# Last block of a streaming encoder step: counting rounds of the top-k search shared between ScalarE and VectorE, selection moved up by five products

## The chip, the cores and the metric

The kernel runs on the 8 cores of one Trainium2 chip as one launch; each core runs its own program, and the time is that of the slowest core in device microseconds. Each core has TensorE (PE), VectorE (DVE), ScalarE (ACT), GpSimd (POOL), and SyncE (SP), which issues the loads. The engines run their own queues in order and meet at semaphores.

## The reference, cut to what matters

A two-layer trunk. In each layer every query token scores all admissible keys with an indexer, keeps the best k, and attends to these alone; beside it a retention group runs, and both are mixed by an output projection.

```python
rel = relu(einsum('bqhd,bsd->bqhs', qi, k_idx_all) * IDX_SCALE)
score = einsum('bqhs,bqh->bqs', rel, wi * IDX_HEAD_SCALE)
score = where(admissible, score, -inf)
_, idx = top_k(score, k_sel)              # 256 of up to 1024 keys
...
probs = softmax(logits of the selected keys)
out = einsum('bqgrk,bqkgd->bqgrd', probs, v_g)
...
h = h + concat(attn * silu(a_gate), ret * silu(r_gate)) @ w_out
h = h + sigmoid(rms_norm(h) @ ple_gate) * (p @ ple_proj)
```

## The kernel before

The prompt's 1024 tokens are eight tiles of 128. Every core projects the keys of all tiles that its own queries may see, and owns some blocks of 64 queries. Cores 0 and 3 own the two halves of the last tile, with 1024 keys; core 1 owns the tile before (896 keys) and core 4 the one before that (768 keys). In the second layer a core with one own tile runs the last block, the `if solo:` part of `program`, and there one list, `order`, sets what every engine does: each engine walks the list and emits its own part of each step. So the place of a step in the list is its place in all queues.

The list is made of **atoms**, mostly a quarter of a 128-token product: `("PJ", name, q)`, six matmuls of 128x512, for the retention keys `rk0..rk7` and values `rv0..rv7` of each tile (the `ag`, `rq` and `rg` products, of the own queries alone, are shorter). Beside them stand:

- `W n`: weight piece n is split into a high and a low f16 part. ScalarE makes the high part (L374); the low part is VectorE's for odd n (L381) and GpSimd's for even n (two instructions, L388 and L390). Five staging buffers go round: piece n + 5 is loaded when piece n has its low part.
- `DEC i`: VectorE multiplies tile i's retention keys by decays (L1788), GpSimd rotates them (five instructions, L1656 to L1661), and `U i` on TensorE (L1980) adds their outer product with the values to the state. `RVC i` is ScalarE's copy of the values (L1586).
- `ROUND n`, n = 0 to 30: the search for the 256th largest score, one bit per round. ScalarE takes the sign of all keys against a bound and sums the signs (L1578); VectorE decides the bit and makes the next bound (L1763, L1765). Rounds 0 to 14 look at the high halves of the score words as int16; then `REBASE` (L1768 to L1771) puts the low halves into `score`, and rounds 15 to 30 look at that. `FOUND` (L1775) ends the search.
- `SEL 0` to `SEL 6`: VectorE marks the selected keys (L1249 to L1263).
- `QK h`: the logits of head h (L2048) go to the one PSUM buffer of their ring; VectorE adds the selection's mask and takes the maximum (L1836), which frees that buffer. So `QK 1` waits until the selection is done and `QK 0` is drained. `EXP`, `P` and `V` are softmax, transposes and products with the values, with the atoms that are left strewn between them.
- `TQ`, `TK`, `INNER`, `INB`, `O`, `M1`: the own tile's retention. `O` needs `ST 6`, VectorE's copy of the state behind `U 6`; `U 7` waits for the buffer that `M1` frees, which comes behind `O`, a square, a sum and a power on four engines.

Two numbers pace the search along the atoms: the list holds 74 atoms, the last round is due at atom `SEARCHED`, the last selection step at atom `CHOSEN`:

```python
while used_atoms < CHOSEN:
    next_atom()
    rounds_to(BITS * used_atoms // SEARCHED)
    if used_atoms > SEARCHED:
        k = SELECT * (used_atoms - SEARCHED - 1) // (CHOSEN - SEARCHED)
        order += [("SEL", x) for x in range(k, SELECT * (used_atoms - SEARCHED) // (CHOSEN - SEARCHED))]
```

Of the kernel before, what the change touches and what calls it, by code (L numbers as in the profile page):

```python
# [63 lines left out]
HIGH_BITS, LOW_BITS = 15, 16  # L64
# [104 lines left out]
def program(nc, I, O, core, tiles, own_last, rows_half, PS, lasting, sets, spills):  # L169

    f32, bf16, f16, i32 = mybir.dt.float32, mybir.dt.bfloat16, mybir.dt.float16, mybir.dt.int32
# [37 lines left out]
    with ExitStack() as ctx:  # L209
# [262 lines left out]
        for layer in range(DEPTH):  # L472
# [794 lines left out]
            if solo:  # L1267
# [21 lines left out]
                TURNS = W // HD  # L1289
                kv_of = lambda h: h * KV // TURNS  # L1290
                score = SC[:, SCORE_AT[t]:SCORE_AT[t] + L]
                key_groups = [range(a, min(a + 4, n_all)) for a in range(0, n_all, 4)]
                n_groups = len(key_groups)
                logits = lambda h: KIT[:, SEQ * (h % 3):SEQ * (h % 3) + L]
# [59 lines left out]
                def after(n, *steps):  # L1354
                    following.setdefault(len(atoms) - 1 + n, []).extend(steps)
# [5 lines left out]
                for name in names:  # L1361
                    for q in range(2 if name == "rk1" else 0, 4):
                        atom(("PJ", name, q))
                    i = int(name[2:] or 0)
                    if name[:2] == "rk":
                        atoms[-1].append(("DEC", i))
                    elif name[:2] == "rv":
                        atoms[-1].append(("RVC", i))
                        if i < last_tile:
                            after(2 if i < newest else 1, ("U", i))  # L1370
                            if i == newest:
                                after(1, ("ST", i))
                                after(2, ("XIN",), ("PIN",))
                        else:
                            after(2, ("TK",), ("TKC",))
                            after(4, ("INNER",))
                            after(5, ("INB",))
                    elif name == "ag":
                        atoms[-1].append(("AGT",))
                        after(1, ("AGM",))  # L1380
                    elif name == "rq":
                        atoms[-1].append(("DEC", "q"))
                        after(4, ("TQ",))
                        after(5, ("TQC",))
# [10 lines left out]
                assert not following  # L1395
                KEPT = 3

                SEARCHED, CHOSEN = len(atoms) * 50 // 73, len(atoms) * 58 // 73
                PACE = len(atoms) - 6
                used_atoms = 0  # L1400

# [83 lines left out]
                with nc.Block() as block:  # L1485
# [38 lines left out]
                    def _(act):  # L1524
# [11 lines left out]
                        for what in order:  # L1536
# [33 lines left out]
                            elif kind == "ROUND":  # L1570
# [4 lines left out]
                                    act.wait_ge(B("rebase"), 3)  # L1575
                                else:
                                    act.wait_ge(B("bound"), 2 * n)
                                nc.scalar.activation(SIGNS[:, 0:L], word_halves(t, 1) if n < HIGH_BITS else score, ACT.Sign, bias=bound(0),  # L1578
                                                     accum_out=tally(0)).then_inc(B("tally"), 1)
                            elif kind == "RVC":  # L1580
                                i = what[1]
# [124 lines left out]
                    def _(dve):  # L1706
# [6 lines left out]
                        for what in order:  # L1713
# [38 lines left out]
                                    dve.wait_ge(B("scored"), TURNS + 1)  # L1752
                            elif kind == "RANKS":
                                search_ranks(dve, S("sc"))
                                nc.vector.tensor_scalar(limit(0), rank[:, 0:1], -2.0, -float(L), ALU.mult, ALU.add)
                                nc.vector.memset(bound(0), 0.5 - (1 << (HIGH_BITS - 1)))
                            elif kind == "SIGNS":
                                search_signs(dve)
                            elif kind == "ROUND":
                                n = what[1]  # L1760
                                bit = 1 << ((HIGH_BITS if n < HIGH_BITS else BITS) - 1 - n)
                                dve.wait_ge(B("tally"), n + 1)
                                nc.vector.tensor_scalar(move(0), tally(0), limit(0), float(bit), ALU.is_lt, ALU.mult).then_inc(B("bound"), 1)  # L1763
                                dve.wait_ge(B("bound"), 2 * n + 1)
                                nc.vector.tensor_scalar(bound(0), move(0), bound(0), -float(bit >> 1), ALU.add, ALU.add).then_inc(B("bound"), 1)  # L1765
                            elif kind == "REBASE":
                                dve.wait_ge(B("bound"), 2 * HIGH_BITS)
                                nc.vector.tensor_scalar(MARKS[:, 0:L], word_halves(t, 1), bound(0), -0.5, ALU.add, ALU.add).then_inc(B("rebase"), 1)  # L1768
                                dve.wait_ge(B("rebase"), 1)
                                nc.vector.scalar_tensor_tensor(score, MARKS[:, 0:L], 65536.0, word_halves(t, 0), ALU.mult, ALU.add).then_inc(B("rebase"), 1)  # L1770
                                nc.vector.memset(bound(0), 0.5 - (1 << (LOW_BITS - 1))).then_inc(B("rebase"), 1)  # L1771
                                dve.wait_ge(B("rebase"), 3)
                            elif kind == "FOUND":
                                dve.wait_ge(B("bound"), 2 * BITS)
                                nc.vector.tensor_scalar(cand[:, 0:1].bitcast(f32), bound(0), -1.0, 0.5, ALU.mult, ALU.add).then_inc(B("rebase"), 1)  # L1775
# [1744 lines left out]
```

## Time and profile before

| | us |
|---|---|
| median of 3 runs (1023.4 to 1026.16) | 1023.78 |
| the profiled execution's own time | 1028.55 |
| span of its slowest core, 3 | 1027.1 |
| span of core 0, the other half of the last tile | 1017.2 |
| spans of cores 1 and 4 (896 and 768 keys) | 951.2 and 842.9 |
| first and last sign pass of the search on core 3 | 876.1 and 948.9 |

The page is that of core 3. Times in the rows count from the start of its span. TensorE is busy 88% of the span, VectorE 68%, ScalarE 52%, GpSimd 39%; what matters here is the last 150 us alone, in which four engines are all close to busy.

### The profile page before, as it was taken

The numbers are of one execution on the slowest core, as the hardware profiler recorded it, in microseconds if no ns is written. First come the engines' busy times: TensorE is split into PE (matmuls) and PEld (weight loads), VectorE is DVE, ScalarE is ACT, GpSimd is POOL, SyncE is SP. The second block draws the span as 40 slices with busy tenths as digits, with TensorE's granted clock in tenths as the row PEclk, the third lists the DMA queues.
The fourth block names the chain that finished last, engine by engine and source line by source line (L and its number), as shares of the span: only waits on it lengthen the run. The fifth ranks groups of instructions, "written<-read, shape, count | busy, mean of one in ns | idle before, by whom it ended". The sixth has DMA issues, their size and how long they took to land. (4 is left out here: it accounts for less than half of the span.)

```text
span 1027.1 us, 16462 instructions; the slowest of 8 cores (39.6 to 1027.1 us)
## 1 busy us (share of the span) xinstructions
PE 901.3 (88%) x5902; PEld 513.3 (50%) x5902; DVE 702.2 (68%) x1452; ACT 530.1 (52%) x1019; POOL 398.3 (39%) x562
## 2 busy tenths in 40 slices
PE   2868988999899999986999999989799978979785
PEld 1543433444455555553666665654455553544355
DVE  2784897776998787865888888552456665555761
ACT  4654784885133433323777666541443445778341
POOL 1770002632244444432533332210433445798740
PEclk9999999899999999996999999999899999989898
DMA  6532212341100000103343242222743313434310
GB/s 229 133 101 66 69 35 82 124 163 43 42 21 11 22 11 15 47 1 125 121 131 99 94 133 88 99 89 81 239 129 118 114 47 95 143 104 144 113 41 15
DMA packets 54289, 91.84 MB, mean 89 GB/s; under 512 B 9520, under 2 KB 20016, under 8 KB 54192
## 3 DMA queue, kind: packets, MB, share of 16 engines
q1 hardware_dynamic: 53776, 90.55, 27.5%
q8 instruction: 51, 0.84, 0.3%
q14 instruction: 46, 0.38, 0.1%
q10 hardware_dynamic: 416, 0.09, 0.0%
HBM read 74.02 MB, written 16.52 MB: 88 GB/s over the span
## 5 line engine op out<-in xcount | busy, mean ns | idle before, releaser
L402 PE MATMUL PS<-W,H 128*128 128x512 f16 (+1 forms) x2256 | 498.2, 377 | 10.2 <-DVE U L2699 3.3
L402 PEld LDWEIGHTS PS<-W,H 128*128 128x128 f16 x2256 | 219.5, 99 | 245.4 <-issue 7.3
L374 ACT ACTIVATE W<-U,cols 128x512 f16<-128x512 f32 (+1 forms) x160 | 108.4, 707 | 15.5 <-DMA U<-w_chunks 11.2
L1225 DVE TENSOR_SCALAR_CACHE_REDUCE KIT<-SC,cand,rank 128x384 bf16<-128x384 f32 (+1 forms) x124 | 107.8, 870 | 3.1
L388 POOL TENSOR_SCALAR U<-U,cols 128x512 f32<-128x512 f32 (+1 forms) x76 | 64.8, 852 | 96.9 <-ACT W L374 96.5
L390 POOL TENSOR_TENSOR W<-U,W 128x512 f16<-128x512 f32 x76 | 94.4, 1242 | 6.3
L381 DVE SCALAR_TENSOR_TENSOR W<-U,cols,W 128x512 f16<-128x512 f32 (+1 forms) x92 | 78.8, 874 | 22.4 <-ACT W L374 21.6
L1897 PE MATMUL PS<-W,H 128*128 128x512 f16 x384 | 88.3, 385 | 3.4 <-DVE U L1806 1.7
L3176 ACT ACTIVATE U<-PS 128x512 f16<-128x512 f32 (+3 forms) x96 | 46.1, 487 | 48.9 <-PE PS L3346 48.6
L1148 ACT ACTIVATE KIT<-SC,st 128x896 bf16<-128x896 f32 (+3 forms) x62 | 67.6, 1090 | 5.5 <-POOL st L1159 3.5
L3297 DVE SCALAR_TENSOR_TENSOR U<-PS,U 128x512 f16<-128x512 f32 (+3 forms) x96 | 52.7, 552 | 25.1 <-ACT U L3176 24.8
L1897 PEld LDWEIGHTS PS<-W,H 128*128 128x128 f16 x384 | 37.5, 99 | 49.8 <-issue 6.7
L2653 POOL TENSOR_TENSOR U<-U,cosT 128x1024 f32<-128x1024 f32 x8 | 18.8, 2355 | 89.4 <-DVE U L2699 89.4
L3139 ACT ACTIVATE KIT<-KIT,st 128x128 f32<-128x128 f32 (+7 forms) x64 | 49.4, 771 | 6.9 <-DVE st L3228 6.7
L3220 DVE CUSTOM_DVE_ANT_0 KIT<-PS,SC 128x128 f32<-128x128 f32 (+7 forms) x64 | 47.9, 748 | 5.4 <-PE PS L3335 5.4
L3346 PE MATMUL PS<-ident,KIT 128*128 128x128 f32 x288 | 50.1, 284 | 1.4 <-ACT KIT L3139 1.4
L3335 PE MATMUL PS<-KP,U 128*128 128x512 f16 (+3 forms) x192 | 45.4, 350 | 6.0 <-DVE st L3220 4.0
L2614 ACT ACTIVATE U<-PS 128x512 f32<-128x512 f32 x8 | 4.8, 597 | 84.0 <-PE PS L402 84.0
L454 DVE SCALAR_TENSOR_TENSOR H<-PS,H 128x512 f16<-128x512 f32 x64 | 42.2, 684 | 7.5 <-ACT H L448 7.3
L3362 PEld LDWEIGHTS PS<-V,U 128*128 128x128 f16 x864 | 38.4, 99 | 11.8 <-DVE U L3297 4.0
L3362 PE MATMUL PS<-V,U 128*128 128x64 f16 x864 | 41.7, 194 | 2.8 <-DVE U L3297 2.8
L3346 PEld LDWEIGHTS PS<-ident,KIT 128*128 128x128 f32 x288 | 36.4, 145 | 13.0 <-ACT KIT L3139 2.3
(315 smaller groups left out, 1440.9 us busy)
## 6 DMA issues: line engine op xcount, KB each, us to landing
U<-w_chunks SPq DMA_DIRECT2D x176, 256.0 KB, 3.1
U<-x_prompt SPq DMA_DIRECT2D x16, 512.0 KB, 4.5
p_spill<-U SPq DMA_DIRECT2D x8, 512.0 KB, 4.6
h_spill<-U SPq DMA_DIRECT2D x8, 512.0 KB, 2.6
U<-h_spill SPq DMA_DIRECT2D x8, 512.0 KB, 4.4
KIT<-p_spill SPq DMA_DIRECT2D x8, 512.0 KB, 5.3
U<-w_kvi SPq DMA_DIRECT2D x16, 164.0 KB, 4.1
q_spill<-U SPq DMA_DIRECT2D x8, 256.0 KB, 3.1
```

Source lines behind the costliest of these rows:

```text
L374: nc.scalar.activation(hi, stage, ACT.Copy, scale=gain).then_inc(S("whi"), 1)
L381: nc.vector.scalar_tensor_tensor(lo, stage, gain, hi, ALU.mult, ALU.subtract).then_inc(S("wlo"), 1)
L388: nc.gpsimd.tensor_scalar(stage, stage, gain, 0.0, ALU.mult, ALU.add).then_inc(S("wscaled"), 1)
L390: nc.gpsimd.tensor_tensor(lo, stage, hi, ALU.subtract).then_inc(S("wlo_pool"), 1)
L402: last = nc.tensor.matmul(b.ap[0:r, 0:w], H16[:, x, k, here], slot[:, y, k, 0:w], start=k == 0 and x + y == 0, stop=k == KT - 1 and x == 1)
L1148: nc.scalar.activation(SIGNS[:, 0:length(t)], source(k), ACT.Sign, bias=bound(k), accum_out=tally(k)).then_inc(S("tally"), 1)
L1225: nc.vector.tensor_scalar(MARKS[:, 0:length(t)], tile_scores(j), cand[:, j:j + 1].bitcast(f32), rank[:, j:j + 1], ALU.is_ge, ALU.add, accu ...
L1897: last = nc.tensor.matmul(b.ap, H16[:, x, k, here], slot[:, y, k, :], start=starts and k == ks[0] and x + y == 0, stop=stops and k == ks[- ...
L3139: nc.scalar.activation(lg, lg, ACT.Exp, bias=NM[:, g % 4:g % 4 + 1], accum_out=DEN[:, 8 * (i % 2) + h:8 * (i % 2) + h + 1]).then_inc(S("pr ...
L3297: nc.vector.scalar_tensor_tensor(lo, src, P_SCALE, hi, ALU.mult, ALU.subtract).then_inc(b.freed, 1)
L3346: last = nc.tensor.transpose(b.ap[0:k, j * P:j * P + P], logits(g)[:, kt * P:kt * P + k], ident[:])
L3362: last = nc.tensor.matmul(o.ap[:, out], PT[m % 3][0:k, 512 * x + j * P:512 * x + j * P + P], V16[0:k, kt, y, at], start=kt == 0 and x + y ...
```

## The change

One counting round is shared. ScalarE signs the first three quarters of the keys (768 of 1024) and VectorE counts the last quarter with a compare that also adds the limit; both start from the same threshold. VectorE then makes the raised threshold, compares the two counts, and lowers the threshold where too few keys lie above it. A round of VectorE has four steps where it had two. The pace changes too: `SEARCHED` goes from 50 to 46 of 73 parts of the list, `CHOSEN` from 58 to 53, so with 74 atoms the last round stands after atom 46 in place of 50 and `QK 0` after atom 53 in place of 58; the `INB` step follows `INNER` at once. The cores 0, 3, 1 and 4 all run this code.

```diff
+                BY_SIGNS = L * 3 // 4
+                threshold, raised, too_few = bound(0), bound(1), move(0)
...
-                            after(4, ("INNER",))
-                            after(5, ("INB",))
+                            after(4, ("INNER",), ("INB",))
...
-                SEARCHED, CHOSEN = len(atoms) * 50 // 73, len(atoms) * 58 // 73
+                SEARCHED, CHOSEN = len(atoms) * 46 // 73, len(atoms) * 53 // 73
...
-                                nc.scalar.activation(SIGNS[:, 0:L], word_halves(t, 1) if n < HIGH_BITS else score, ACT.Sign, bias=bound(0),
+                                keys = word_halves(t, 1) if n < HIGH_BITS else score
+                                nc.scalar.activation(SIGNS[:, 0:BY_SIGNS], keys[:, 0:BY_SIGNS], ACT.Sign, bias=threshold, scale=-1.0,
                                                      accum_out=tally(0)).then_inc(B("tally"), 1)
...
+                                if n == 0:
+                                    dve.wait_ge(S("sc"), 8)
+                                elif n != HIGH_BITS:
+                                    dve.wait_ge(B("bound"), 2 * n)
+                                nc.vector.tensor_scalar(MARKS[:, 0:L - BY_SIGNS], keys[:, BY_SIGNS:L], threshold, limit(0), ALU.is_ge, ALU.add,
+                                                        accum_out=lost[:, 0:1]).then_inc(B("pass"), 1)
+                                nc.vector.tensor_scalar(raised, threshold, float(bit >> 1) if bit > 1 else 0.0, None, ALU.add).then_inc(B("pass"), 1)
                                 dve.wait_ge(B("tally"), n + 1)
-                                nc.vector.tensor_scalar(move(0), tally(0), limit(0), float(bit), ALU.is_lt, ALU.mult).then_inc(B("bound"), 1)
+                                dve.wait_ge(B("pass"), 2 * n + 2)
+                                nc.vector.tensor_scalar(too_few, tally(0), 0.5, lost[:, 0:1], ALU.mult, ALU.is_gt).then_inc(B("bound"), 1)
                                 dve.wait_ge(B("bound"), 2 * n + 1)
-                                nc.vector.tensor_scalar(bound(0), move(0), bound(0), -float(bit >> 1), ALU.add, ALU.add).then_inc(B("bound"), 1)
+                                nc.vector.scalar_tensor_tensor(threshold, too_few, -float(bit), raised, ALU.mult, ALU.add).then_inc(B("bound"), 1)
```

The rest of the diff keeps the new sign of the threshold (ranks, rebase, found).

Three places show what the new list does to the queues of core 3. First VectorE, two rounds in the middle of the high bits; L1763 and L1765 are the two steps of a round before, L381 is the low part of a weight piece, L1788 a decay product.

```order
L381 SCALAR_TENSOR_TENSOR W_3<-U,cols,W_3 128x512
L1763 TENSOR_SCALAR st<-st 128x1
L1765 TENSOR_SCALAR st<-st 128x1
L1788 TENSOR_TENSOR U<-PS,U 128x256
L1763 TENSOR_SCALAR st<-st 128x1
```

The same place now; L1769 is the compare on 256 keys, L1771 the raised threshold, L1774 and L1776 the decision and the new threshold.

```order
L381 SCALAR_TENSOR_TENSOR W_3<-U,cols,W_3 128x512
L1769 TENSOR_SCALAR KIT,lost<-SC,st 128x256
L1771 TENSOR_SCALAR st<-st 128x1
L1774 TENSOR_SCALAR st<-st,lost 128x1
L1776 SCALAR_TENSOR_TENSOR st<-st 128x1
L1799 TENSOR_TENSOR U<-PS,U 128x256
```

Where a weight piece stands ahead of a round, the compare now stands behind that piece in VectorE's queue; before, only the decision did, which waits for ScalarE anyway.

Second, VectorE at the rebase (L1768 to L1771 before, L1779 to L1782 now), with the decay product of tile 3 (128x512). Before:

```order
L1765 TENSOR_SCALAR st<-st 128x1
L1788 TENSOR_TENSOR U<-PS,U 128x512
L1768 TENSOR_SCALAR KIT<-SC,st 128x1024
L1770 SCALAR_TENSOR_TENSOR SC<-KIT,SC 128x1024
L1771 MEMSET st 128x1
```

And now:

```order
L381 SCALAR_TENSOR_TENSOR W_3<-U,W_3 128x512
L1779 TENSOR_SCALAR KIT<-SC,st 128x1024
L1781 SCALAR_TENSOR_TENSOR SC<-KIT,SC 128x1024
L1782 MEMSET st 128x1
L1769 TENSOR_SCALAR KIT,lost<-SC,st 128x256
L1771 TENSOR_SCALAR st<-st 128x1
L1774 TENSOR_SCALAR st<-st,lost 128x1
L1776 SCALAR_TENSOR_TENSOR st<-st 128x1
L1799 TENSOR_TENSOR U<-PS,U 128x512
```

The decay product of tile 3 has moved from ahead of the rebase to behind it and behind a whole round; the weight piece ahead of that product (26, GpSimd's) stands behind that round on ScalarE too.

Third, TensorE from `U 5` (L1980 before, L1991 now) to the logits (L2048, L2059); L1897 and L1908 are the products of six matmuls each. Before:

```order
L1980 MATMUL PS<-U 128x128 x4
L1897 MATMUL PS<-W_3,H_3 128x512 x36
L2048 MATMUL PS<-KP_3,U 128x512 x4
L1897 MATMUL PS<-W_3,H_3 128x512 x6
L2048 MATMUL PS<-KP_3,U 128x512 x4
```

And now:

```order
L1991 MATMUL PS<-U 128x128 x4
L1908 MATMUL PS<-W_3,H_3 128x512 x6
L2059 MATMUL PS<-KP_3,U 128x512 x4
L1908 MATMUL PS<-W_3,H_3 128x512 x6
L2059 MATMUL PS<-KP_3,U 128x512 x4
```

Five products of six matmuls have moved from ahead of `QK 0` to behind `QK 1`.

## Rows read from the trace of the kernel before

**Rows 1.** Busy time by stretch (core 3): search, then selection, then after the wait.

```profile
core 3: us, PE busy (x) PEld busy (x) DVE busy (x) ACT busy (x) POOL busy (x), PEclk, DMA share, GB/s
876.07:950.95 74.88, 66.55 (x412) 35.75 (x411) 39.47 (x94) 62.26 (x108) 62.35 (x67) 0.95 0.40 127
951.12:967.18 16.06, 9.71 (x46) 4.21 (x43) 15.27 (x15) 4.55 (x7) 13.42 (x9) 0.89 0.29 96
968.47:990.62 22.15, 20.90 (x154) 12.52 (x155) 10.89 (x20) 11.93 (x21) 12.08 (x14) 0.88 0.27 87
```

**Rows 2.** Timeline of TensorE: start, duration, engine, line; idle time before in brackets.

```profile
925.30 13.46 PE L1897 MATMUL PS<-W,H 128*128 128x512 f16 x60
...
959.38 1.46 PE L1897 MATMUL PS<-W,H 128*128 128x512 f16 x6
968.47 1.89 PE L2048 MATMUL PS<-KP,U 128*128 128x512 f16 x4 [7.63 <-DVE st L1836]
```

**Rows 3.** Timeline of ScalarE, core 3: a round with nothing between (1024 keys).

```profile
891.98 1.14 ACT L1578 ACTIVATE KIT<-SC,st 128x1024 bf16<-128x1024 int16 x1
...
893.74 1.15 ACT L1578 ACTIVATE KIT<-SC,st 128x1024 bf16<-128x1024 int16 x1 [0.53 <-DVE st L1765]
```

**Rows 4.** The same on core 4, whose rounds have 768 keys.

```profile
694.51 0.92 ACT L1578 ACTIVATE KIT<-SC,st 128x768 bf16<-128x768 int16 x1
...
696.05 0.93 ACT L1578 ACTIVATE KIT<-SC,st 128x768 bf16<-128x768 int16 x1
```

**Rows 5.** Groups by line and shape: VectorE's compares of layer one, and single-column steps.

```profile
L1225 DVE TENSOR_SCALAR_CACHE_REDUCE KIT<-SC,cand,rank 128x512 bf16<-128x512 f32 x31 | 24.9, 802 | 0.7
L1225 DVE TENSOR_SCALAR_CACHE_REDUCE KIT<-SC,cand,rank 128x384 bf16<-128x384 f32 x31 | 20.7, 669 | 0.8
...
L3228 DVE TENSOR_SCALAR st<-st 128x1 f32<-128x1 f32 x64 | 9.8, 154 | 2.2
```

**Rows 6.** The same view from 870 to 952 us: VectorE's low parts of weight pieces.

```profile
L381 DVE SCALAR_TENSOR_TENSOR W<-U,cols,W 128x512 f16<-128x512 f32 x14 | 14.1, 1007 | 13.7 <-ACT W L374 12.9
```

**Rows 7.** Timeline: a round behind an odd weight piece, and piece 42.

```profile
886.99 0.72 ACT L374 ACTIVATE W<-U,cols 128x512 f16<-128x512 f32 x1 [2.71 <-DMA U<-w_chunks]
887.74 0.96 DVE L381 SCALAR_TENSOR_TENSOR W<-U,cols,W 128x512 f16<-128x512 f32 x1 [2.97 <-ACT W L374]
888.88 0.21 DVE L1763 TENSOR_SCALAR st<-st 128x1 f32<-128x1 f32 x1 [0.18 <-ACT KIT L1578]
...
941.95 0.72 ACT L374 ACTIVATE W<-U,cols 128x512 f16<-128x512 f32 x1 [0.43 <-DMA U<-w_chunks]
```

**Rows 8.** Timeline: tile 3's decay product and the start of its rotation.

```profile
912.13 0.68 DVE L1788 TENSOR_TENSOR U<-PS,U 128x512 f32<-128x512 f32 x1
...
916.42 1.27 POOL L1656 TENSOR_TENSOR U<-U,cosT 128x512 f32<-128x512 f32 x1
```

**Rows 9.** Timeline of VectorE from the end of the search to the first logits.

```profile
950.93 0.15 DVE L1775 TENSOR_SCALAR cand<-st 128x1 f32<-128x1 f32 x1
...
953.55 1.66 DVE L381 SCALAR_TENSOR_TENSOR H<-U,cols,H 128x512 f16<-128x512 f32 x1 [0.68 <-ACT H L374]
...
956.34 0.68 DVE L1788 TENSOR_TENSOR U<-PS,decay 128x512 f32<-128x512 f32 x1
...
967.18 1.23 DVE L1836 CUSTOM_DVE_ANT_0 KIT<-PS,SC 128x1024 f32<-128x1024 f32 x1
```

**Rows 10.** Timeline around the last products and the last two outer products.

```profile
987.09 2.75 PE L1897 MATMUL PS<-W,H 128*128 128x512 f16 x12
...
989.88 0.60 ACT L1586 ACTIVATE U<-PS 128x512 f32<-128x512 f32 x1 [1.73 <-PE PS L1897]
...
990.62 1.13 PE L1980 MATMUL PS<-U 128*128 128x128 f32 x8
...
992.39 0.68 DVE L1794 COPY ST<-PS 128x512 f32<-128x512 f32 x1
...
996.84 1.26 PE L1980 MATMUL PS<-U 128*128 128x128 f32 x8 [2.09 <-DVE U L1821]
```

More of the change, by code:

```diff
@@ L1754, in _ @@
                                 search_ranks(dve, S("sc"))
-                                nc.vector.tensor_scalar(limit(0), rank[:, 0:1], -2.0, -float(L), ALU.mult, ALU.add)
-                                nc.vector.memset(bound(0), 0.5 - (1 << (HIGH_BITS - 1)))
+                                nc.vector.tensor_scalar(limit(0), rank[:, 0:1], 1.0, 0.5 * BY_SIGNS, ALU.mult, ALU.add)
+                                nc.vector.memset(threshold, float(1 << (HIGH_BITS - 1)) - 0.5)
                             elif kind == "SIGNS":
@@ L1761, in _ @@
                                 bit = 1 << ((HIGH_BITS if n < HIGH_BITS else BITS) - 1 - n)
+                                keys = word_halves(t, 1) if n < HIGH_BITS else score
+                                if n == 0:
[4 more added lines that the diff above has]
+                                                        accum_out=lost[:, 0:1]).then_inc(B("pass"), 1)
@@ L1764, in _ @@
                                 dve.wait_ge(B("bound"), 2 * n + 1)
-                                nc.vector.tensor_scalar(bound(0), move(0), bound(0), -float(bit >> 1), ALU.add, ALU.add).then_inc(B("bound"), 1)
+                                nc.vector.scalar_tensor_tensor(threshold, too_few, -float(bit), raised, ALU.mult, ALU.add).then_inc(B("bound"), 1)
                             elif kind == "REBASE":
                                 dve.wait_ge(B("bound"), 2 * HIGH_BITS)
-                                nc.vector.tensor_scalar(MARKS[:, 0:L], word_halves(t, 1), bound(0), -0.5, ALU.add, ALU.add).then_inc(B("rebase"), 1)
+                                nc.vector.tensor_scalar(MARKS[:, 0:L], word_halves(t, 1), threshold, 0.5, ALU.subtract, ALU.subtract).then_inc(B("rebase"), 1)
@@ L1769, in _ @@
                                 dve.wait_ge(B("rebase"), 1)
                                 nc.vector.scalar_tensor_tensor(score, MARKS[:, 0:L], 65536.0, word_halves(t, 0), ALU.mult, ALU.add).then_inc(B("rebase"), 1)
-                                nc.vector.memset(bound(0), 0.5 - (1 << (LOW_BITS - 1))).then_inc(B("rebase"), 1)
+                                nc.vector.memset(threshold, float(1 << (LOW_BITS - 1)) - 0.5).then_inc(B("rebase"), 1)
                                 dve.wait_ge(B("rebase"), 3)
@@ L1774, in _ @@
                                 dve.wait_ge(B("bound"), 2 * BITS)
-                                nc.vector.tensor_scalar(cand[:, 0:1].bitcast(f32), bound(0), -1.0, 0.5, ALU.mult, ALU.add).then_inc(B("rebase"), 1)
+                                nc.vector.tensor_scalar(cand[:, 0:1].bitcast(f32), threshold, 1.0, 0.5, ALU.mult, ALU.add).then_inc(B("rebase"), 1)
                                 dve.wait_ge(B("rebase"), 4)
```

## The prediction, made before the changed kernel ran

> **What bounds it now.** I read the spans of the cores first: core 3 ends last, core 0 ten microseconds before it (1027.1 and 1017.2 us in the table) with the same program on the other half of the tile, so core 3 alone sets the time and its last block is what the change touches. Then the waits of TensorE in that block, and the longest of them is one wait of 7.63 us: the second logits product stands in the queue until VectorE has finished the selection and drained the first [rows 2]. So the end of the kernel is "end of the selection, plus what is left behind it", and the table by stretches says what that is. In the search (74.88 us) TensorE, ScalarE and GpSimd are busy 66.55, 62.26 and 62.35 us and VectorE only 39.47; in the selection VectorE is busy 15.27 of 16.06 us; behind the wait TensorE is busy 20.90 of 22.15 us [rows 1]. The reader is to see the last figure above all: behind the selection there is almost no idle time on TensorE, so a product that is moved there is paid for in full.
>
> **The round itself.** With nothing between two rounds, one costs 893.74 - 891.98 = 1.76 us with 1024 keys [rows 3]. Core 4 already signs 768 keys, and there it costs 696.05 - 694.51 = 1.54 us [rows 4]. So sharing gives 0.21 us a round on ScalarE, a quarter of the keys for an eighth of the time, if VectorE's quarter is hidden.
>
> The compare on 256 keys doesn't occur before. The same form took 0.802 us for 512 elements and 0.669 us for 384 [rows 5], 0.133 us for 128; one step further down is 0.54 us. The raised threshold is a single-column step, 0.15 us [rows 5]. Together 0.7 us, against ScalarE's pass with its sum, about 1.0 us (1.54 less the 0.53 us that ScalarE idles for the decision [rows 3]). So a round whose compare starts with the sign pass hides it.
>
> Here the Trainium skill speaks against the split, and more mildly than the rows. "Perfetto Trace Analysis", section "Optimizing Scalar/DVE Operations", says that every operation of these engines carries a fixed data-access cost, so that larger operations pay and smaller ones don't; its figure for VectorE on SBUF is about 60 ns. An estimate from that page and the 0.96 GHz of "VectorE: DVE Perf Modes", section "Specifications", would be 256 cycles and 0.06 us, 0.33 us for the compare in place of 0.54, and the forecast below would come out some 2 us lower. The rows of this kernel decide, and they show twice that fixed cost and more.
>
> **Where the compare does not hide.** VectorE's queue is in order, and a compare behind the low part of a weight piece starts when that is done. Before, ScalarE begins piece 13 at 886.99, VectorE's low part starts 0.75 us later, and the decision falls at 888.88, 1.89 us after the piece began [rows 7]. Now the decision needs 0.75, then the low part (1.007 us on the mean of 14 [rows 6]), then the 0.7 us of compare and raised threshold: 2.46 us. Instead of gaining 0.21 us, such a round loses 0.57 us. In the new list 14 of the 31 compares stand right behind a low part; in four of these an even piece stands between on ScalarE and covers it; one more stands behind the gate's product, which itself comes behind a low part. That leaves 11. A loss is hidden in part where ScalarE has pieces to split before its next sign pass. I take 0.35 us, more than half of 0.57, since most of these rounds are followed by one piece at most.
>
> Sum for the search: 20 rounds x 0.21 = 4.2 us gained; 11 x 0.35 = 3.9 us lost; and three pieces (about 0.62 us each on ScalarE's queue) and one copy of values (0.5 us) that stood between the rounds stand behind them now, 2.3 us gained. The search ends 2.6 us sooner.
>
> The bounds. At best nothing lags, but round 30 stands behind piece 42, whose data ScalarE waited for until 941.95 [rows 7]; with its 0.72 us and a round of 1.54 us the search can't end before 944.2, against 950.93 [rows 9]: 6.7 us. At worst all 11 lose 0.57 us (6.3), and the five rounds behind a decay product lose another 0.3 us each (0.6 + 0.7 against the 1.0 us of the signs): 4.2 - 6.3 - 1.5 + 2.3 = 1.3 us later.
>
> A second price lies in the rebase: tile 3's decay product was done at 912.13, ahead of it, and the rotation began at 916.42 when GpSimd came free [rows 8]. It now stands behind the rebase and one more round, and ScalarE splits piece 26 behind that round, so GpSimd runs dry and the rotation comes about 2 us later. TensorE's `U 3` then waits longer; at this point that costs nothing, because TensorE waits at `QK 1` anyway. It counts only if the selection were early.
>
> **The selection.** From 950.93 to the first mask at 967.18 it takes 16.25 us. In it VectorE waits 0.68 us for piece 47 and makes tile 7's decay product, 0.6 us of its queue (0.68 us less the overlap) [rows 9]. Three low parts stand in it before and three now; the decay product goes behind the first logits, and piece 47 now comes at the end of the steps, when it has landed. Gain 1.3 us. So the wait of TensorE ends 2.6 + 1.3 = 3.9 us sooner.
>
> **What is left behind it.** TensorE reaches `QK 0` five products sooner and does them after `QK 1` instead. 60 matmuls take 13.46 us [rows 2], so six take 1.35 us less the seam, 1.33 us, and five products 6.7 us, in a stretch without idle time to take them up. The slow start behind the wait (1.89 us for four matmuls [rows 2]) is in both kernels, as the wait stays near 7 us. At the end two more things change places. The last values' product now has `U 6` right behind it; `U 6` waits for ScalarE's copy, which began at 989.88, 0.04 us after the product's end, and takes 0.60 us [rows 10]: 0.7 us of idle time where a pair of transposes and products with values stood (0.8 us, 989.84 to 990.62), which is now done earlier. One further pair stands before `U 6` instead of behind it: 0.8 us. Against that, VectorE's state copy, which waited for a low part until 992.39, comes about 0.45 us sooner after `U 6`, and the chain from there to `U 7` at 996.84 with it. Together about 1.0 us. `INB` next to `INNER` costs nothing: it delays tile 6's decay product by some 0.5 us, and the rotation of about 5 us has the four last products (5.3 us) and two pairs to hide behind.
>
> Sum: - 3.9 + 6.7 + 1.0 = 3.8 us longer. In general the time changes by 6.4 us less the gain of the search: from - 0.3 us (gain 6.7) to + 7.7 us (loss 1.3). The profiled execution's 1028.55 us would become 1032.35. That execution lies 4.8 us over the median of the runs; the median would go from 1023.78 to 1027.6 us.
>
> **The rivals.**
> *The compares hide everywhere.* For it: VectorE is idle half of the search [rows 1]. Against it: the queue order above. The search would end at 944.2, and the time is that of before less 0.3: 1023.5 us.
> *The search runs away from its covers: faster.* For a clear gain the search has to end over 9.5 us sooner, before 941.4, so piece 42 has to come some 3 us earlier, and that only when GpSimd and TensorE gain too: TensorE idles 8.3 us in the search [rows 1], in part for products that VectorE gates behind a round. If 4 us of that come back, the search ends 10 us sooner and the time is 1023.78 + 6.4 - 10 = 1020.2 us. Against it: the decay product of tile 3 comes later, not sooner.
> *Everything behind VectorE comes late.* The low parts that meet a rotation take 1.2 us and more, the rounds all lose their 0.57 us, and later decay products delay the pieces: the bound above, 1031.5 us.
>
> **The numbers.** About 0.3% (3.1 us) can be told from no change here. Forecast (search 0.5 to 5 us sooner, time + 1.4 to + 5.9): 0.55, of which 0.36 is slower by more than 0.3% and 0.19 is not. Compares hidden: 0.22, of which 0.20 is no change and 0.02 a gain, where pieces come a little sooner besides. Faster: 0.08. All late: 0.15, slower. Faster in sum 0.10, same 0.39, slower 0.51. The range goes from 1022.0 (under the second case, whose own gains it takes in) to 1031.5 (the worst bound).
>
> **What would show it.** Right: sign passes near 0.93 us; compares near 0.54 us; in rounds behind an odd piece the decision about 2.4 us after ScalarE began the piece; the end of the search near 948; the selection near 15 us; TensorE's wait at the second logits again 6 to 9 us; 28 to 32 us from it to `U 6` (22.15 now). Wrong: if that wait has gone, the search was faster than I think and the five products are paid by time that was idle; if the compares take 0.35 us, most lags vanish.

## The result, and the profile after

The changed kernel is slower: 1030.93 us median of 5 runs (1028.18 to 1033.13) against 1024.59 us for the kernel before in the same session; ratio 1.0054, 95% interval 1.0031 to 1.0076, that is 5.5 us (3.2 to 7.8). In the profiled execution (1033.13 us) and in one other of the five (1031.62 us) core 0 ran at a lower clock than usual (0.935 and 0.938) and ended last; the rows below are of core 3 (span 1025.3 us), whose clock was as before (0.966 and 0.961).

The stages of the last block, core 3. Each column is the difference of two rows of the same timelines: first sign pass to the end of the search (`FOUND`), to the first drain (`QK 0` on VectorE), second logits product `QK 1` to `U 6`, `U 6` to `U 7`, and `U 7` to the end of the span. From drain to `QK 1` it is 1.29 us in both.

| us | search | selection | QK 1 to U 6 | U 6 to U 7 | U 7 to end | block |
|---|---|---|---|---|---|---|
| before | 74.86 | 16.25 | 22.15 | 6.22 | 30.26 | 151.03 |
| after | 72.44 | 15.06 | 29.69 | 6.28 | 29.25 | 154.01 |
| forecast of the difference | -2.6 | -1.3 | +8.2 | -0.45 | 0 | +3.8 |
| difference | -2.42 | -1.19 | +7.54 | +0.06 | -1.01 | +2.98 |

The same three stretches as [rows 1], of the changed kernel: length, then busy time of each engine, and TensorE's granted clock.

```profile
core 3: us, PE busy (x) PEld busy (x) DVE busy (x) ACT busy (x) POOL busy (x), PEclk, DMA share, GB/s
871.29:943.73 72.44, 63.33 (x395) 33.76 (x394) 58.79 (x185) 54.46 (x105) 57.01 (x61) 0.95 0.41 131
943.73:958.79 15.06, 6.71 (x34) 3.24 (x32) 14.89 (x14) 3.35 (x6) 14.15 (x10) 0.87 0.21 70
960.08:989.77 29.69, 27.85 (x201) 15.89 (x201) 14.01 (x25) 16.10 (x28) 16.14 (x18) 0.91 0.20 65
```

The reader is to see the last line: 7.5 us longer than in [rows 1], with 6.95 us more of TensorE's busy time and still only 1.8 us idle. That is the five products (30 of the 47 additional matmuls), paid in full, and one more pair of transposes and products with values. VectorE's busy time in the search has risen from 39.47 to 58.79 us.

TensorE's timeline of the changed kernel, to set beside [rows 2] and [rows 10]:

```profile
949.65 1.03 PE L2059 MATMUL PS<-KP,U 128*128 128x512 f16 x4
950.51 1.46 PE L1908 MATMUL PS<-W,H 128*128 128x512 f16 x6
960.08 1.89 PE L2059 MATMUL PS<-KP,U 128*128 128x512 f16 x4 [8.11 <-DVE st L1847]
...
989.77 1.13 PE L1991 MATMUL PS<-U 128*128 128x128 f32 x8 [0.78 <-ACT U L1588]
...
996.05 2.05 PE L1991 MATMUL PS<-U 128*128 128x128 f32 x8 [3.18 <-DVE U L1832]
```

The wait at `QK 1` is still there, 8.11 us, and TensorE stands idle in it while five products lie behind it. `U 6` now waits for ScalarE's copy (0.78 us), as forecast.

A round behind an odd piece, to set beside [rows 7] (ScalarE's high part, VectorE's low part, compare, decision):

```profile
882.06 0.72 ACT L374 ACTIVATE W<-U,cols 128x512 f16<-128x512 f32 x1 [1.74 <-DMA U<-w_chunks]
...
882.81 1.21 DVE L381 SCALAR_TENSOR_TENSOR W<-U,cols,W 128x512 f16<-128x512 f32 x1 [1.24 <-ACT W L374]
...
883.94 0.53 DVE L1769 TENSOR_SCALAR_CACHE_REDUCE KIT<-SC,st 128x256 bf16<-128x256 int16 x1
...
884.65 0.21 DVE L1774 TENSOR_SCALAR st<-st,lost 128x1 f32<-128x1 f32 x1
...
885.10 0.94 ACT L1580 ACTIVATE KIT<-SC,st 128x768 bf16<-128x768 int16 x1 [1.40 <-DVE st L1776]
```

The decision falls 884.65 - 882.06 = 2.59 us after the piece began, against 1.89 before, and ScalarE, whose sign pass was long over, waits 1.40 us for it. Over the whole search the waits have changed sides. After, and then before (engine, line, whom it waited for, us in total, times, longest):

```profile
ACT KIT L1580 <- DVE st L1776: 12.2, 16, 1.9
...
DVE st L1774 <- ACT KIT L1580: 5.3, 13, 0.5
```

```profile
DVE st L1763 <- ACT KIT L1578: 23.7, 26, 1.5
...
ACT KIT L1578 <- DVE st L1765: 2.1, 4, 0.5
```

So it is now ScalarE that waits for VectorE, in 16 of the 31 rounds. Its groups between 871 and 955 us (busy time, mean ns of one, idle time before):

```profile
L1776 DVE SCALAR_TENSOR_TENSOR st<-st 128x1 f32<-128x1 f32 x31 | 11.3, 365 | 1.1
L1769 DVE TENSOR_SCALAR_CACHE_REDUCE KIT<-SC,st 128x256 bf16<-128x256 f32 x16 | 8.5, 532 | 0.2
...
L1774 DVE TENSOR_SCALAR st<-st,lost 128x1 f32<-128x1 f32 x31 | 6.6, 214 | 7.3 <-ACT KIT L1580 5.3
L1771 DVE TENSOR_SCALAR st<-st 128x1 f32<-128x1 f32 x31 | 4.5, 146 | 0.0
```

Compare (0.53 us) and raised threshold (0.146) are as forecast. The threshold step `L1776` isn't: the forecast had no term for it, which leaves it at the 0.214 us of the step that it replaces (`L1765`), and it takes 0.365 on the mean.

### The profile page after: what moved, and what is told of

Read it like the earlier page. It is cut to its first block and busy times, and to the rows that moved or that the text cites. A ratio compares the mean times of both kernels' runs of the same rounds, so it can differ in the third digit from the quotient of the medians.

```text
span 1031.4 us, 16578 instructions; the slowest of 8 cores (41.3 to 1031.4 us)
## 1 busy us (share of the span) xinstructions
PE 921.1 (89%) x5902; PEld 519.9 (50%) x5902; DVE 720.3 (70%) x1544; ACT 524.9 (51%) x1019; POOL 398.7 (39%) x562
## 5 line engine op out<-in xcount | busy, mean ns | idle before, releaser
L402 PEld LDWEIGHTS PS<-W,H 128*128 128x128 f16 x2256 | 219.3, 99 | 245.5 <-issue 7.5
L1908 PE MATMUL PS<-W,H 128*128 128x512 f16 x384 | 106.6, 441 | 1.7 <-PEq L860 1.7
L381 DVE SCALAR_TENSOR_TENSOR W<-U,cols,W 128x512 f16<-128x512 f32 (+1 forms) x92 | 76.6, 849 | 21.9 <-ACT W L374 21.9
L1908 PEld LDWEIGHTS PS<-W,H 128*128 128x128 f16 x384 | 41.4, 110 | 58.9 <-issue 58.3
```

What stands on the lines that cost most here:

```text
L381: nc.vector.scalar_tensor_tensor(lo, stage, gain, hi, ALU.mult, ALU.subtract).then_inc(S("wlo"), 1)
L402: last = nc.tensor.matmul(b.ap[0:r, 0:w], H16[:, x, k, here], slot[:, y, k, 0:w], start=k == 0 and x + y == 0, stop=k == KT - 1 and x == 1)
L1908: last = nc.tensor.matmul(b.ap, H16[:, x, k, here], slot[:, y, k, :], start=starts and k == ks[0] and x + y == 0, stop=stops and k == ks[- ...
```

## The experiments

The first theory was that of the forecast: the five products cost most, and sharing gains a little. Its rival: the shared rounds cost by themselves. All stages are of core 3 of one profiled execution, the ratios of 5 rounds against the kernel before on the same chip.

| | ratio, 95% interval | search | selection | QK 1 to U 6 | U 6 to end | block |
|---|---|---|---|---|---|---|
| before | 1 | 74.86 | 16.25 | 22.15 | 36.48 | 151.03 |
| the change | 1.0054 (1.0031 to 1.0076) | 72.44 | 15.06 | 29.69 | 35.53 | 154.01 |
| e1 shared rounds, old pace | 1.0034 (1.0019 to 1.0050) | 79.16 | 14.80 | 21.86 | 37.23 | 154.34 |
| e2 old rounds, new pace | 1.0019 (1.0003 to 1.0036) | 69.43 | 15.26 | 30.08 | 35.17 | 151.23 |
| e3 threshold, one tensor | 1.0043 (1.0026 to 1.0059) | 72.31 | 15.35 | 29.65 | 35.30 | 153.90 |
| e4 shared, logits at 58 | 1.0010 (0.9992 to 1.0029) | 72.42 | 20.63 | 20.68 | 35.96 | 150.97 |
| e5 old rounds, logits at 58 | 0.9986 (0.9964 to 1.0007) | 69.53 | 20.67 | 22.00 | 37.11 | 150.60 |
| e6 compare first | 1.0043 (1.0018 to 1.0069) | 71.85 | 15.07 | 28.52 | 37.57 | 154.30 |
| e7 old rounds, selection over 7, logits at 58 | 0.9971 (0.9948 to 0.9994) | 69.70 | 19.60 | 20.83 | 36.90 | 148.31 |
| e8 as e7, free rounds shared | 0.9959 (0.9933 to 0.9985) | 69.94 | 18.80 | 21.80 | 37.40 | 149.22 |
| e9 products behind `QK 0` | 0.9985 (0.9957 to 1.0013) | 69.69 | 15.27 | 23.69 | 37.54 | 147.48 |
| e10 idle compare | 1.0042 (1.0025 to 1.0060) | 72.05 | 15.28 | 29.73 | 35.31 | 153.66 |
| e11 compare first, one tensor | 1.0062 (1.0031 to 1.0094) | 70.36 | 15.83 | 28.52 | 37.49 | 153.48 |
| e12 as e9, four atoms denser | 1.0002 (0.9975 to 1.0029) | 65.11 | 14.44 | 22.80 | 38.01 | 152.12 |

**The two halves of the change, each alone.** e1, the changed kernel with the old pace:

```diff
-                SEARCHED, CHOSEN = len(atoms) * 46 // 73, len(atoms) * 53 // 73
+                SEARCHED, CHOSEN = len(atoms) * 50 // 73, len(atoms) * 58 // 73
```

> The changed kernel with its sharing kept and the order's pace put back (search over 50 of 73 atoms, first product at 58). The theory (the five products that lost the selection's cover cost most of the loss, and sharing by itself gains little, since the compare stands behind a low part in half of the rounds and the threshold step is longer than it was): the five products run under the wait of TensorE again, first logits product to U 6 about 22 us as before, the search between 1 us longer and 2.5 us shorter than before, the time 2.5 us below to 1 us above the kernel before. The rival that the shared rounds cost by themselves: the time stays where the changed kernel's is, about 5 us above before. The rival of the lower clock of one core: no difference to before but in the clock.

e2, the kernel before with the new pace (and `INNER`, `INB` in one atom as in the change):

```diff
-                SEARCHED, CHOSEN = len(atoms) * 50 // 73, len(atoms) * 58 // 73
+                SEARCHED, CHOSEN = len(atoms) * 46 // 73, len(atoms) * 53 // 73
```

> The kernel before with the new pace alone (search over 46 of 73 atoms, first product at 53; INNER and INB in one atom as in the change), all keys on ScalarE. The theory: the loop's rounds stand denser, the search (first sign to its end) is about as long as before, 74 us to 76 us, the selection about 15 us as in the change, and first logits product to U 6 about 30 us, 7 us longer than before: 4 to 8 us above the kernel before. The rival that the pace is harmless and the shared rounds cost: within 1.5 us of the kernel before.

Neither theory was right. With the sharing alone the search is 4.3 us longer than before, where I had allowed 1 us at most, and the time 3.5 us above. With the pace alone it is 5.4 us shorter, which nearly pays for the five products (+7.9). By the ratios each half costs, 3.5 us (1.9 to 5.1) and 1.9 us (0.3 to 3.7); the sum agrees with the 5.5 us of the change, but within wide intervals. The blocks, of one execution each, are 3.3 and 0.2 us longer, and that of the change 3.0. VectorE's end of the search and TensorE's wait in e2 (its first sign pass began at 874.97, so the search is 944.40 - 874.97):

```profile
944.40 0.15 DVE L1774 TENSOR_SCALAR cand<-st 128x1 f32<-128x1 f32 x1
...
959.66 1.23 DVE L1835 CUSTOM_DVE_ANT_0 KIT<-PS,SC 128x1024 f32<-128x1024 f32 x1
```

```profile
960.95 1.89 PE L2047 MATMUL PS<-KP,U 128*128 128x512 f16 x4 [8.12 <-DVE st L1835]
...
991.03 1.13 PE L1979 MATMUL PS<-U 128*128 128x128 f32 x8 [0.78 <-ACT U L1585]
```

So at one and the same pace the shared rounds make the search 72.44 - 69.43 = 3.0 us longer. Of the 31 rounds, taken from the end of one threshold step to the end of the next, 20 became longer, by 8.0 us in all, and 11 shorter, by 5.0.

**Is it VectorE's work?** e10 is e2 with the compare and the raised threshold in the place that the change gives them, their results unused; all keys are still signed on ScalarE.

```diff
+                                nc.vector.tensor_scalar(MARKS[:, 0:L // 4], keys[:, L * 3 // 4:L], bound(0), limit(0), ALU.is_ge, ALU.add,
+                                                        accum_out=lost[:, 0:1]).then_inc(B("pass"), 1)
+                                nc.vector.tensor_scalar(st[:, 140:141], bound(0), float(bit >> 1) if bit > 1 else 0.0, None, ALU.add).then_inc(B("pass"), 1)
                                 dve.wait_ge(B("tally"), n + 1)
```

> The rounds of before at the pace of the change, all 1024 keys signed on ScalarE, and beside each round VectorE's compare on 256 keys and its raised threshold in the place where the change has them, their results unused: the sharing's cost without its gain. The theory that VectorE's added 0.7 us a round lengthens the search and ScalarE's shorter pass gives little back: search 72 to 76 us against 69.4 us without them, the time 2 to 6 us above the run with the new pace alone. The rival that the shared decision (two results to wait for, the longer threshold step) is what costs: search within 1 us of 69.4 us.

72.05 us, 2.6 more than e2: the 0.7 us on VectorE alone costs nearly all that the sharing costs, and the time goes up with it (1.0042 against 1.0019; the two intervals overlap, so by the times alone it would not be shown). The search of e2, then of e10:

```profile
874.97:944.40 69.43, 59.42 (x391) 31.69 (x389) 37.30 (x91) 59.98 (x105) 56.69 (x60) 1.00 0.41 135
```

```profile
873.64:945.69 72.05, 63.73 (x384) 34.58 (x383) 51.88 (x184) 60.35 (x105) 56.71 (x60) 0.91 0.41 132
```

VectorE's busy time rises by 14.6 us and ScalarE's by 0.4. TensorE's clock was 1.00 in the first and 0.91 in the second, and its busy time is higher for fewer matmuls. Two more runs of the old rounds at this pace, e5 and e9 (below), tell what a lower clock does to the search; e5:

```profile
873.50:943.03 69.53, 60.94 (x383) 33.41 (x382) 37.37 (x91) 59.98 (x105) 56.71 (x60) 0.95 0.42 135
```

At 0.95 the search took 69.53 us in e5 and 69.69 in e9, at most 0.3 us more than at 1.00. So the clock is not what made the change's 72.44 us: at the same 0.95 the shared rounds cost 2.8 to 2.9 us. What 0.91 adds in e10 no run shows by itself.

**Which part of VectorE's work?** e3 writes the threshold step with one tensor operand:

```diff
-                                nc.vector.scalar_tensor_tensor(threshold, too_few, -float(bit), raised, ALU.mult, ALU.add).then_inc(B("bound"), 1)
+                                nc.vector.tensor_scalar(threshold, too_few, -float(bit), raised, ALU.mult, ALU.add).then_inc(B("bound"), 1)
```

> The changed kernel with its threshold step written as a tensor_scalar, the raised threshold handed in as the scalar of the partition, so that one operand alone is a tensor. If the step waits because it takes two tensor operands while GpSimd reads: it is back near 0.21 us from a mean of 0.365, 20 rounds gain up to 3.1 us in the search, and the time is 1.5 to 4 us below the changed kernel, 1 to 4 us above the kernel before. If the step's length has another cause (the chain of the rounds, not the operand): its mean stays above 0.3 us and the time stays within 1 us of the changed kernel's.

The step was as expected, its group now

```profile
L1776 DVE TENSOR_SCALAR st<-st 128x1 f32<-128x1 f32 x31 | 6.6, 214 | 1.1
```

but the search did not follow: 72.31 us, with 4.7 us less in VectorE's threshold steps. The time (1.0043) was not told apart from the change's either, where 1.5 to 4 us less were expected. e6 writes the compare of round n + 1 right behind the threshold of round n, ahead of the low part:

```diff
+                                if n in (0, HIGH_BITS):
+                                    compare(n)
                                 dve.wait_ge(B("tally"), n + 1)
...
+                                if n + 1 not in (HIGH_BITS, BITS):
+                                    compare(n + 1)
```

> The changed kernel with VectorE's compare and raised threshold written right behind the threshold of the round before, ahead of the low part that stands between the rounds. If the place of the compare in VectorE's queue is what lengthens the search: the rounds that take 2.4 to 3.5 us now take 2.2 to 2.8, the search is 69.5 to 71.5 us against 72.4 us, and the time is 1 to 3 us below the changed kernel. If the cause is the work on VectorE as such, wherever it stands: the low parts come 0.7 us later and hold up GpSimd's or TensorE's work instead, the search stays at 72 us or more, and the time within 1 us of the changed kernel.

71.85 us: 0.6 us shorter, between what was expected of the two causes (69.5 to 71.5, or 72 and more). e11 has both edits:

> The shared rounds with the compare ahead of the low part and the threshold step with one tensor operand, both at once; each alone left the search at 71.9 and 72.3 us. If each hid behind the other: search 69 to 71 us, the time 1.5 to 3 us below the changed kernel. If what costs is the work on VectorE beside the low parts, in whatever order: 71 us or more, within 1 us of the changed kernel.

70.36 us, 2.1 us shorter than the change, though the two alone gave 0.1 and 0.6: each delay hid behind the other. So 2.1 of the sharing's 3.0 us lie in the compare's place and in the threshold step. The other 0.9 us stay open. What has grown is ScalarE's wait for weight pieces from memory, in e2 and then in e11:

```profile
ACT W L374 <- DMA U<-w_chunks: 4.3, 3, 2.9
```

```profile
ACT W L374 <- DMA U<-w_chunks: 10.0, 4, 3.1
```

It is 5.7 us longer in e11; that this holds the 0.9 us is argued, not shown. The time missed its expectation (1.0062, not told apart from the change's). In the profiled executions U 6 to the end was 37.5 us in e11 and e6 against 35.5, for a reason of TensorE's clock, told at the end.

**What the sharing could gain.** e4 and e5 have the pace of 46 with the first logits at 58, with shared and with old rounds:

```diff
-                SEARCHED, CHOSEN = len(atoms) * 46 // 73, len(atoms) * 53 // 73
+                SEARCHED, CHOSEN = len(atoms) * 46 // 73, len(atoms) * 58 // 73
```

> The changed kernel with its rounds dense (search over 46 of 73 atoms), but the first logits product at 58 as before, so that twelve products lie between the search's end and it. The theory: the five products are under the selection again, the wait of TensorE at the second logits product falls from about 8 us to 1 to 4 us, first logits product to U 6 is about 22 us as before, and since the search ends about 2 us sooner than before, the time is 1 to 4 us below the kernel before. The rival that the shared rounds cost by themselves: 3 us or more above the kernel before.

> The rounds of before (all keys on ScalarE), search over 46 of 73 atoms, first logits product at 58: the run with shared rounds at this pace, less the sharing. The theory that the sharing itself lengthens the search by 3 us (72.4 us against 69.4 us at the same pace, because the compare stands behind a low part) and the denser rounds alone shorten it by 5: search 69 to 70 us, TensorE's wait at the second logits product 3 to 6 us, first logits product to U 6 about 21 us, the time 2 to 4 us below the run with shared rounds at this pace and 1 to 3 us below the kernel before. The rival that the twelve products under the selection set the end at this pace, whatever the rounds do: the same time as the shared rounds within 1 us.

Search 72.42 and 69.53 us: the same 2.9 us again. The time did not show it as clearly (1.0010 and 0.9986, intervals that overlap), and e4 came out between its theory (1 to 4 us below before) and the rival (3 us or more above). In both the selection is 20.6 us long. There the tile's decay product and five low parts stand among its steps, and VectorE waits for the high part of one of them (4.64 us in e4, 3.00 in e5).

e7 keeps the selection's seven atoms and lets five more follow before `QK 0`; e8 shares rounds there, but only the free ones, those with no low part of VectorE ahead of them (13 of 31; in the other 18 ScalarE signs all 1024 keys):

```diff
-                    if used_atoms > SEARCHED:
+                    if SEARCHED < used_atoms <= SELECTED:
```

> The rounds of before, search over 46 atoms, the steps of the selection over the next 7 as in the change, and the first logits product at 58 as before: the five products stand under the wait that the change left without them. The theory that they cost their full length only because they stand behind the wait: search 69.5 us, selection 15 to 16.5 us, the wait at the second logits product 1 to 4 us, first logits product to U 6 20.5 to 22 us, block 144 to 147 us against 151 us, the time 4 to 7 us below the kernel before. The rival that low parts and products pushed to the selection's end come back as waits behind it: not more than 2 us below the kernel before.

```diff
+                                signed = L if n in whole else BY_SIGNS
+                                nc.scalar.activation(SIGNS[:, 0:signed], keys[:, 0:signed], ACT.Sign, bias=threshold, scale=-1.0,
```

> The order of the run with the selection over 7 atoms and the logits at 58, and rounds shared only where no low part of VectorE stands between them and the round before (there ScalarE signs all 1024 keys); the raised threshold stands right behind the threshold, which is written with one tensor operand. If sharing gains in the free rounds alone: those rounds take 1.50 to 1.56 us against 1.78 us, the search is 66.5 to 68.5 us, and the time 1 to 3 us below the run with all keys on ScalarE. If the arrival of the pieces sets the search, not the free rounds: the search is 69 us or more and the time is the same within 1 us.

In e8 ten of the 13 free rounds are shorter, as expected (1.56 against 1.77 us), 10 x 0.21 = 2.1 us; the other three are 0.06 to 0.16 us longer. The search is not shorter: 69.94 against 69.70 us. Three rounds in which ScalarE waits for a weight piece from memory take it back (6.09 for 5.61 us, 3.28 for 2.87, 3.71 for 2.44). ScalarE's waits in the search of e7, then of e8:

```profile
ACT W L374 <- DMA U<-w_chunks: 4.7, 3, 3.1
```

```profile
ACT W L374 <- DMA U<-w_chunks: 6.9, 3, 3.6
```

The three waits are 2.2 us longer.

So the rival held at this pace: what the free rounds gained went into waiting for the pieces. Both kernels beat the kernel before, by 0.3 and 0.4%, and can't be told from one another. e7 fell short of its 4 to 7 us, for VectorE's drain stands behind the tile's decay product and two low parts:

```profile
958.21 1.64 DVE L1263 TENSOR_SCALAR SC<-SC 128x1024 f32<-128x1024 f32 x1
959.88 0.69 DVE L1787 TENSOR_TENSOR U<-PS,decay 128x512 f32<-128x512 f32 x1
960.49 0.74 DVE L381 SCALAR_TENSOR_TENSOR H<-U,cols,H 128x512 f16<-128x512 f32 x1
962.96 1.31 DVE L381 SCALAR_TENSOR_TENSOR H<-U,cols,H 128x512 f16<-128x512 f32 x1 [1.73 <-ACT H L374]
964.19 1.21 DVE L1835 CUSTOM_DVE_ANT_0 KIT<-PS,SC 128x1024 f32<-128x1024 f32 x1
```

The selection's last step ends at 959.85 and the drain begins 4.3 us later.

**The five products under the wait.** e9 puts them between `QK 0` and `QK 1`, behind the drain; e12 is four atoms denser:

```diff
                 for h in range(3):
                     order.append(("QK", h))
                     next_atom()
+                    while h == 0 and used_atoms < len(atoms) * 58 // 73:
+                        next_atom()
```

> The rounds of before at the pace of the change (search over 46 atoms, selection over 7, first logits product at 53), with the five products written between the first and the second logits product, so that TensorE does them while it would wait for the first drain, and VectorE's drain stands ahead of their low parts. The theory that the five products cost 7 us only for want of idle time behind the wait: search 69.5 us, selection 15.3 us, the wait at the second logits product 1 to 4 us in place of 8, second logits product to U 6 21 to 24 us, block 143 to 146 us, the time 5 to 8 us below the kernel before. The rival that the products wait there for low parts or banks which VectorE frees behind the drain: the second logits product comes 3 us or more later than 961 us, and the time is 1 to 3 us below the kernel before.

> As the run with the five products between the logits products, but four atoms denser: search over 42 of 73 atoms, first logits product at 49, nine products between it and the second. If the pace of the rounds alone sets the search: 66 to 68 us, block 2 to 3 us shorter than in that run, the time 7 to 11 us below the kernel before. If the arrival of the weights sets it: search 69 us or more, and the wait goes over into waits for low parts, the time no lower than in that run.

TensorE in e9, and then in e12:

```profile
948.26 1.03 PE L2049 MATMUL PS<-KP,U 128*128 128x512 f16 x4
949.12 6.64 PE L1898 MATMUL PS<-W,H 128*128 128x512 f16 x30
958.27 1.20 PE L2049 MATMUL PS<-KP,U 128*128 128x512 f16 x4 [2.51 <-DVE st L1837]
...
981.96 1.13 PE L1981 MATMUL PS<-U 128*128 128x128 f32 x8
```

```profile
941.60 1.03 PE L2049 MATMUL PS<-KP,U 128*128 128x512 f16 x4
...
951.23 2.07 PE L1981 MATMUL PS<-U 128*128 128x128 f32 x8 [4.73 <-POOL U L1662]
...
962.39 1.03 PE L2049 MATMUL PS<-KP,U 128*128 128x512 f16 x4
```

In e9 the five products (30 matmuls, 6.64 us) lie where TensorE waited. The wait falls from 8.12 to 2.51 us, and `QK 1` to `U 6` from 30.1 to 23.7: this is the price of their place, shown directly. The block is 3.75 us shorter than in e2; the time (0.9985) is not told apart from before, so the 5 to 8 us were not had. Its twelve runs spread from 1019.7 to 1030.8 us, which leaves the interval wide. In e12 the search is another 4.6 us shorter, more than either expectation, and then TensorE waits 4.73 us for the rotation before `U`, so that `QK 1` comes later than in e9: there the wait changed its place, and nothing was gained.

## Why the prediction was right, and where it was wrong

The sum held, in part by luck: block +3.0 us against +3.8, the median (1030.93 us against the forecast 1027.6) within the range but near its upper end of 1031.5, slower by more than 0.3% as forecast. By the ratio the loss, 5.5 us, was larger than the forecast, and the forecast lies in its interval. Point by point:

- **Core 3 alone sets the time**: so in three of the five runs; in the other two core 0 ended last.
- **The five products** (+6.7 and their end): right. `QK 1` to `U 6` rose by 7.5 us against the forecast 8.2, and e9, where it is 6.4 us shorter than in e2, shows that the place is what costs.
- **The selection** (-1.3): right, -1.2. The wait stayed (8.1 us), as said.
- **The search** (-2.6): right as a sum (-2.4) and wrong in its terms. The failing step is "20 rounds x 0.21 = 4.2 us gained; 11 x 0.35 = 3.9 us lost", which gave the sharing a gain of 0.3 us. It cost 3.0 us at this pace (e2 against the change) and 4.3 at the old one (e1). The gain of a free round is real (0.21 us in ten of 13) and had no effect on the search in e8; and the decision of a round behind an odd piece came later by 0.70 us (2.59 against 1.89 [rows 7]), where I had 0.57 and took 0.35. The 0.13 us above 0.57 are the low part's: the compare began 1.13 us after its start, where the sum had 1.007.
- **The denser rounds** (2.3 us of the -2.6): mis-sized, 5.4 us in e2. I had counted only what ScalarE no longer does in between. But TensorE and GpSimd, busy 66.55 and 62.35 of 74.88 us [rows 1], leave more out: 60.94 and 56.71 in e5, with the same pace as e2 and the clock of before (0.95), 5.6 us less each. That they, and not ScalarE's queue, give the 5.4 us is argued from these rows and from e12, where four more atoms gave 4.6 us; no run parts them. The two errors, 3.3 and 3.1 us, cancelled, and that is luck.
- **The compare**: right. On 256 keys it took 0.523 to 0.540 us against 0.54 from the rows. The estimate of 0.33 us worked out from the Trainium skill's "Perfetto Trace Analysis", section "Optimizing Scalar/DVE Operations", was too low. That section adds that a profiled duration holds about twice the fixed cost, by which the estimate would be 0.39 us, still too low; the trace decides.
- **The threshold step**: not in the prediction as a cost. It was taken as unchanged, and is 0.15 us longer on the mean, 31 times. It costs only together with the compare's place (e3, e6, e11).
- **The end**: the -0.45 us before `U 7` were not there (6.28 us against 6.22); the -1.0 from `U 7` on was not forecast and is the clock, below. Up to `U 7` the block is 4.0 us longer.
- **The rival** "the compares hide everywhere" fell, and so did "faster". "Everything behind VectorE comes late" was nearer for the mechanism (low part, compare and threshold in one queue) than its chance of 0.15 said; the denser pace covered it.

## What to carry to other kernels

A loop that goes back and forth between two engines does not have slack on the second engine just because that engine is half idle: what counts is what stands ahead of the new work in its queue when the other engine waits for the result. Test an edit of two halves by each half alone, at the same pace, before a sum that comes out right is taken as proof of its terms. And work that leaves a stretch with idle time costs its full length where it arrives, if there is no idle time there. So put it ahead of the instruction that waits (here between `QK 0` and `QK 1`), not behind it; then look where the wait has gone, as in e12.

## What the runs showed of the hardware

**A single-column step can wait until a GpSimd instruction ends.** The threshold step of the change took 0.158 to 0.932 us. GpSimd's and VectorE's timeline at one of the longest:

```profile
880.41 1.15 POOL L390 TENSOR_TENSOR W<-U,W 128x512 f16<-128x512 f32 x1
880.64 0.93 DVE L1776 SCALAR_TENSOR_TENSOR st<-st 128x1 f32<-128x1 f32 x1
```

They end together, at 881.56 and 881.57 us. So it is in all 20 threshold steps of the change that took more than 0.2 us: a GpSimd instruction was running when the step began, and the step ended within 0.02 us of that instruction's end. The other 11 took 0.158 to 0.161 us. The same step with one tensor operand (e3) took 0.212 to 0.215 us in all 31 rounds, most of them beside a GpSimd instruction. This is what the Trainium skill's "SBUF — State Buffer", section "Who interferes with whom", says: a VectorE instruction with two inputs in SBUF contends with a GpSimd instruction that reads SBUF, and one with at most one such input, outside the modes that use both ports, does not. The trace agrees, down to a step of one column.

**TensorE's clock behind the last wait is worth up to 2 us.** Behind `U 7` the same 36 matmuls took 4.05 us in the kernel before and 2.16 us after:

```profile
1000.14 4.05 PE L423 MATMUL PS<-W,H 128*64 128x256 f16 x36 [0.93 <-DVE H L436]
```

```profile
1000.15 2.16 PE L423 MATMUL PS<-W,H 128*64 128x256 f16 x36 [0.93 <-DVE H L436]
```

In e11 they took 4.05 us too. The stretch up to the start of the next instruction shows a granted clock of 0.50 (1.2 GHz) in e11 and, in the second line, of 1.00 (2.4 GHz) in the changed kernel:

```profile
1000.80:1004.78 3.98, 3.98 (x36) 3.11 (x37) 0.88 (x3) 0.00 (x0) 0.00 (x0) 0.50 0.25 70
```

```profile
1000.15:1002.24 2.09, 2.09 (x36) 1.89 (x37) 0.88 (x3) 0.00 (x0) 0.00 (x0) 1.00 0.44 125
```

In both TensorE had waited 3.18 us for VectorE ahead of `U 7`, and then did the same work in 4.10 us. The clock was 0.97 in that wait and 0.61 in the 4.10 us in the changed kernel, and 0.78 and 0.50 in e11, where it had fallen sooner; why, no run shows. With the 36 matmuls 1.9 us shorter and `U 7` itself 0.8 us longer (2.05 us against 1.26 [rows 10]), the end of the change is 1.0 us shorter than before. The change, e2, e3, e4 and e10 had the clock back in time; the kernel before and the other runs had not. So 1 to 2 us of a stage's gain can vanish there, and blocks of one profiled execution compare no better than that.
